# Token lists 1104 places apart instead of 1024, and the first output-projection weights asked for in the last recurrence chunk

**Profiler page.** How to read it: one execution, slowest core, us unless ns; L and a number is a source line. 1 busy time by engine, 2 the same in 40 slices (tenths; PEclk the granted TensorE clock), 3 DMA queues, 4 the chain that set the end, 5 groups by cost and what they waited for, 6 DMA issues and landing times. The chain is left out here.

```text
span 2986.7 us, 50653 instructions
## 1 busy us (share of the span) xinstructions
PE 2700.3 (90%) x19900; PEld 2544.1 (85%) x19900; DVE 1101.4 (37%) x2456; ACT 655.4 (22%) x1239; POOL 518.1 (17%) x749
## 2 busy tenths in 40 slices
PE   8998899789997898982999999999999999999980
PEld 7885687378887888982999999999999999999980
DVE  2108522457763404362223232322323323333328
ACT  3118512323332213220111111111111111111111
POOL 0000000434430000043121212112121121121114
PEclk9999999789998999986999999999999999999995
DMA  7110252000003010144978888888888999999977
GB/s 250 34 29 15 74 188 70 12 20 20 19 12 134 18 58 12 58 58 148 327 251 291 304 293 305 297 306 300 307 292 311 320 315 319 322 317 318 323 253 274
DMA packets 348098, 565.56 MB, mean 189 GB/s; under 512 B 40848, under 2 KB 125200, under 8 KB 347984
## 3 DMA queue, kind: packets, MB, share of 16 engines
q1 hardware_dynamic: 328656, 521.54, 51.2%
q0 software_dynamic: 19360, 42.87, 4.6%
HBM read 505.49 MB, written 58.87 MB: 189 GB/s over the span
## 5 line engine op out<-in xcount | busy, mean ns | idle before, releaser
L2422 PE MATMUL experts_up<-experts_xs,g_pieces 128*128 128x144 f32 (+2 forms) x8192 | 1014.3, 287 | 52.7 <-DVE experts_xs L2319 52.7
L2422 PEld LDWEIGHTS experts_up<-experts_xs,g_pieces 128*128 128x128 f32 x8192 | 1011.3, 196 | 53.2 <-issue 53.2
L2274 POOL DMA_INDIRECT experts_x<-h_rows,experts_index x198 | 192.0, 970 | 1054.1 <-DVE experts_xs L2319 999.2
L2445 PE MATMUL experts_down<-experts_hs,g_across 128*128 128x144 f32 (+2 forms) x3072 | 374.7, 284 | 0.0
L2445 PEld LDWEIGHTS experts_down<-experts_hs,g_across 128*128 128x128 f32 x3072 | 371.7, 191 | 0.0
L2381 DVE TENSOR_SCALAR experts_glu<-experts_up,experts_bias 128x176 f32<-128x176 f32 x256 | 101.8, 398 | 648.4 <-PE experts_up L2422 648.4
L2299 ACT ACTIVATE experts_sig<-experts_glu 128x352 f32<-128x352 f32 x128 | 63.6, 497 | 939.7 <-DVE experts_lin L2383 939.7
L2306 ACT ACTIVATE experts_yT<-experts_down,experts_bias 128x176 f32<-128x176 f32 x256 | 104.4, 408 | 361.5 <-PE experts_down L2445 291.1
L2372 DVE COPY experts_bias<-g_bias 128x24 f32 x32 | 5.8, 182 | 373.9 <-ACT experts_yT L2306 373.9
L2434 PE MATMUL experts_down<-experts_hs,g_across 128*128 128x144 f32 (+2 forms) x1024 | 128.4, 284 | 0.0
L2434 PEld LDWEIGHTS experts_down<-experts_hs,g_across 128*128 128x128 f32 x1024 | 125.4, 191 | 0.0
(11 more groups left out here) (417 smaller groups left out, 4039.9 us busy)
## 6 DMA issues: line engine op xcount, KB each, us to landing
g_pieces<-in_w_dram SPq DMA_DIRECT2D x132, 2048.0 KB, 8.2
g_across<-in_w_dram SPq DMA_DIRECT2D x64, 2048.0 KB, 9.7
y_rows<-experts_y SPq DMA_DIRECT2D x132, 192.0 KB, 3.8
y_rows<-rkv_empty SPq DMA_DIRECT2D x33, 512.0 KB, 5.7
g_across<-in_w_ckv_dram SPq DMA_DIRECT2D x8, 1024.0 KB, 10.0
h_raw<-in_w_in_dram SPq DMA_DIRECT2D x15, 512.0 KB, 4.2
m_u<-in_x_dram SPq DMA_DIRECT2D x8, 512.0 KB, 9.7
g_across<-in_w_in_dram SPq DMA_DIRECT2D x8, 512.0 KB, 3.9
```

The source lines that it names most:

```text
L2274: pool.indirect_dma_start(x[:, g, :], None, quarters, bass.IndirectOffsetOnAxis(ap=index[:, 1, g:g + 1], axis=0)).then_inc(x_in, 16)
L2422: ins = pe.matmul(up[:, u % 4, l * N:l * N + w], raw[c][:, k, at:at + 255:2], xs[:, k, 0:w], start=(k == 0), stop=(k == 7), skip_group_che ...
L2445: ins = pe.matmul(down[:, n % 4, 0:w], raw[4 + n // 4][:, k, (n % 4) * P:(n % 4 + 1) * P], hs[:, k, 0:w], start=(k == 0), stop=(k == 7), s ...
```

**Starting point.**

- time, median of 3 runs: 2985.23 us (2981.04 to 2988.23)
- profiled execution, its own time: 2988.34 us
- its span: 2986.7 us
- granted TensorE clock, mean: 0.948 of full speed
- TensorE matmul busy: 2700.3 us (90%)
- VectorE busy: 1101.4 us (37%)
- ScalarE busy: 655.4 us (22%)
- GpSimd busy: 518.1 us (17%)

**Task.**

```python
x = x + concat([y_rwkv, y_diff]) @ w_out            # recurrence and attention heads, one output projection
x = x + cross_attention(rms_norm(x), rms_norm(mem)) # 256 memory tokens, output projection w_co
x = x + moe_ffn(rms_norm(x))                        # 4 of 32 experts for each token
out = rms_norm(x)

# inside moe_ffn
logits = h @ w_router + b_router
top_vals, top_idx = top_k(logits, 4)                # 1024 x 4 assignments
order = argsort(top_idx.reshape(-1))                # the tokens of each expert, in a list
hid = x_pad[tok] @ w1[e] + b1[e]                    # rows gathered by the list of expert e
y = clamped_swiglu(hid) @ w2[e] + b2[e]
```

**Patch.** The lists in `row_token` begin `PITCH` = 1104 places apart (4,416 bytes) instead of 1024 (4,096 bytes). SyncE issues the first two parts of `w_out` at the end of its block in `rwkv_chunks`, once the values of the last chunk have been copied out of `u`, into the quarter of `u` that held them. For that, `u` is made at the outermost level; the residual `x` and the weight buffers, once tensors of their own, are now views of it.

```diff
-def rwkv_chunks(nc, u, a, sig, kkn, fall, masks, outputs, gate, C):
+def rwkv_chunks(nc, u, a, sig, kkn, fall, masks, outputs, gate, C, next_w, next_raw, next_in):
...
                 relay(0, True)
                 with sp.Fori(0, NCH - 1) as i:
                     relay(i + 1, False)
+
+                sp.wait_ge(ahead_act.sem, ahead_act.value("v", NCH - 1))
+                for c in range(2):
+                    load_column_part(sp, next_w, next_raw, next_in, c, 256)
...
-def project_and_norm(nc, name, lhs, w, x, gain, C, load, high, low, raw, next_w, next_raw, next_in):
+def project_and_norm(nc, name, lhs, w, x, gain, C, load, high, low, raw, w_in, next_w, next_raw, next_in):
...
-        w_in = [S.sem(f"w_in{c}") for c in range(2)]
...
                 def part(c):
-                    if c >= 2:
-                        sp.wait_ge(dve_steps.sem, dve_steps.value(f"w{c - 2}"))
-                    sp.dma_start(raw[:, c % 2], w[:, c * COLS:(c + 1) * COLS].rearrange("(k p) n -> p k n", p=P)).then_inc(w_in[c % 2], 16)
-                part(0)
-                part(1)
+                    sp.wait_ge(dve_steps.sem, dve_steps.value(f"w{c - 2}"))
+                    load_column_part(sp, w, raw, w_in, c, COLS)
                 sp.dma_start(gains[:], row_to_all(gain)).then_inc(gain_in, 16)
...
-LISTED = -(-(NE * T_ALL + SLOTS) // P) * P
+PITCH = T_ALL + 80
+LISTED = -(-(NE * PITCH + SLOTS) // P) * P
...
-                dve.scalar_tensor_tensor(column[:, 1:2], column[:, 0:1], float(T_ALL), column[:, 1:2], ALU.mult, ALU.add).then_inc(*dve_steps.step("source"))
+                dve.scalar_tensor_tensor(column[:, 1:2], column[:, 0:1], float(PITCH), column[:, 1:2], ALU.mult, ALU.add).then_inc(*dve_steps.step("source"))
...
-                pool.iota(room[:], pattern=[[T_ALL, NE]], base=0, channel_multiplier=0,
+                pool.iota(room[:], pattern=[[PITCH, NE]], base=0, channel_multiplier=0,
...
+        u = G.sb("u", [P, 12, 1024])
+        x = u[:, 0:8, :].rearrange("p a n -> p (a n)")
+        held = u[:, 8:12, :].rearrange("p (j a) n -> p j (a n)", j=2).rearrange("p j (k n) -> p j k n", n=256)
+        w_out_in = [G.sem(f"w_out_in{j}") for j in range(2)]
...
-            u = M.sb("u", [P, 12, 1024])
...
-                rwkv_chunks(nc, u, a, sig, kkn, fall, masks, u[:, 4:8, :], yT, C)
+                rwkv_chunks(nc, u, a, sig, kkn, fall, masks, u[:, 4:8, :], yT, C, I["w_out"][0], held, w_out_in)
...
-        x = G.sb("x", [P, 8 * 1024])
...
-        raw = W.sb("raw", [P, 2, 8, 256])
+        raw = held
```

More of the change, by code:

```diff
@@ L2590, in build @@
         recycle(nc)
-        x = G.sb("x", [P, 8 * 1024])
         W = scope(nc, top, "held")
-        raw = W.sb("raw", [P, 2, 8, 256])
+        raw = held
         first_raw = raw[:, 0].rearrange("p k n -> p (k n)").rearrange("p (j k n) -> p j k n", j=2, k=8)
-        w_out_in, q_in, w_co_in = ([W.sem(f"{n}{j}") for j in range(2)] for n in ("w_out_in", "q_in", "w_co_in"))
+        q_in, w_co_in = ([W.sem(f"{n}{j}") for j in range(2)] for n in ("q_in", "w_co_in"))
         with ExitStack() as c:
@@ L2599, in build @@
             project_and_norm(nc, "w_out", across, I["w_out"][0], x, I["norm_cross_g"][0], C, load=I["x"][0], high=high, low=low,
-                             raw=raw, next_w=I["w_cq"][0], next_raw=first_raw, next_in=q_in)
+                             raw=raw, w_in=w_out_in, next_w=I["w_cq"][0], next_raw=first_raw, next_in=q_in)
             S = scope(nc, c, "cr")
```

**After the run.** The kernel now needs 0.9% less time.

The changed kernel takes 2961.3 us (median of 5 runs, 2949.33 to 2962.2) beside 2985.07 us before (5 runs, 2981.04 to 2988.23): ratio 0.991, 95% interval 0.9896 to 0.9924, or 23 to 31 us less.

The account below looks back on a forecast made before the run. The prediction saw TensorE standing still at two seams, awaiting output-projection weights and the scatters before the expert stage. Gains of 4 + 22 + 2 = 28 us, 27 with a little left, took 2985 to 2958 us, range 2951 to 2976.

Parts of the forecast that it names:

- early weights: Between last recurrence chunk and output projection: first weights requested during that chunk are ready, so product moves up about 4 us.
- drain of the scatters: GpSimd's idle time before the expert stage: writes queue at a shared 4,096-byte offset; spreading cuts 24 us to some 2.
- four-byte writes wherever they land: Rival for GpSimd's wait after the last scatter: addresses do not matter; only 4 us come, time 2981 us.
- transfers held up before the drain: Routing stage, ahead of GpSimd's idle time: DMA transfers held up by the queued writes give back perhaps 2 us more.
- tiles of x: Output projection: these loads are issued earlier too, so they should not become the new wait; no size given.
- the one taken off: A little idle time left behind the last scatter lowers the summed gain from 28 to 27 us.
- way to a slower kernel: Scatters before the expert stage: spread writes touch more places, finishing in 40 us instead of 24; 2997 us; slower 0.03.

**Why the prediction was right.**

**What the time came from.** The main cause is the pitch. With the pitch alone the kernel took 2963.6 us instead of 2983.5 (ratio 0.9929, 0.9906 to 0.9952); with the early weights alone 2977.0 us (0.9975, 0.9961 to 0.9989). The product of the two ratios, 0.990, is close to that of the whole change, 0.991. Of the 27.0 us between the two profiles 23.2 belong to the pitch: 19.94 behind the last scatter and 3.22 before it.

**The drain of the scatters.** The prediction took GpSimd's 24.22 us of idle time behind the last scatter for writes that queue because all lists start at one offset of every 4,096 bytes. It gave this three chances in four, and 22 us to the pitch. The mechanism holds as far as addresses go: GpSimd's idle time is 24.22 us with a pitch of 4,096 bytes, 32.31 with 8,192, 4.28 with 4,160 and 4.28 with 4,416. That rules out the rival that it belongs to four-byte writes wherever they land. The size was a little off: this idle time, the drain, fell by 19.94 us, since 4.28 us stay, the barrier behind the scatters included, and not 2. What in the memory the shared offset collides on, no run here showed. Nor do the runs say whether a shorter distance than 4,096 bytes would collide too, as none was run; that all lists fill at about one pace was assumed and not counted. The Trainium skill ("DMA: Bandwidth & Descriptors", section "Latency and other measured facts") reports slower copies of 16 KiB rows where the rows lie a large power of two apart, 164 GB/s at 2 MiB and 103 at 4 MiB beside 207 at 512 KiB, and that 4 KiB of padding brought the full rate back at 4 MiB where 192 bytes did not. Here, with scattered words, the sizes are others: lists 4 KiB apart already cost 20 us, and 64 bytes more between them cured it, so the measurement decides.

**How the drain could be told from the profile before.** GpSimd stood idle and the DMA engines had nothing on record: not one packet between 1362 and 1374 us of the profile before, and with the old pitch and early weights not one between 1336 and 1360 us, while GpSimd waited for its scatters. An idle engine in the DMA view is thus no proof that a transfer has landed. The Trainium skill ("DMA: Bandwidth & Descriptors", section "Two DMAs through the same engine are not ordered") says that the read and the write side of an engine are separate queues; writes outstanding behind finished records agree with that, but no run here looks into the queue. A sign that pointed to the scatters ahead of time came earlier: DMA engines marked full that moved only 9 to 41 GB/s in the routing stage, where a row store after the change runs at some 400. It shows that transfers were held up; that the addresses did it was shown by the runs with other pitches.

**The transfers held up before the drain.** The prediction gave 2 us to transfers held up ahead of the last scatter; they were worth 3.2. GpSimd's wait of 3.57 us for a row store went, and the last scatter is issued 6.51 us earlier, 3.29 of them brought along from the output projection. With the pitch alone, too, the last scatter came 146.69 us behind the first product with `w_co`, instead of 149.91 before.

**The early weights.** The prediction gave 4 us, the whole wait for the first transfer of `w_out`. TensorE's idle time ahead of the stage fell by 4.2 us (14.07 to 9.88). The transfer is now issued at 867.42 us, right behind the last transfer that the recurrence itself makes (866.84 us, before 866.21), and from that one to the first activation cast it is 38.0 us before and after, so the early transfer costs the last chunk nothing. The tiles of x, loaded for the residual, did not become a new wait, as the prediction said: VectorE's sums wait for products (54.7 us), as before (54.5). Of the gain 3.29 us were still there at the cross-attention's output projection.

**The sum.** The prediction added 4 us for the weights, 22 for the drain and 2 for the held-up transfers and took one off, 27 us; the two profiles differ by 27.0. That it fits so closely is luck: the terms of the drain and of the held-up transfers erred by 2 and 1 us in opposite directions, and the 22 already left 2 us standing in the drain, so the one taken off for a rest there counted it twice. The median moved by 23.8 us, to 2961.3 beside a forecast of 2958. The execution profiled before, at 2988.34 us, lay 3.3 us above its median, and the runs of the changed kernel spread over 13 us, so these 3 us carry no message.

**The way to a slower kernel.** The prediction's rival, that writes spread over more places drain more slowly, in 40 us, did not happen; the drain became much longer, 32.31 us, only where the lists kept a shared offset at twice the distance.

**What to carry to other kernels.**

Where many small writes go to lists, rows or bins that fill in step, do not let these begin a large power of two apart (4,096 and 8,192 bytes here): 64 bytes of displacement brought back the 20 us that the shared offset had cost. Look for it where DMA engines are full at a few tens of GB/s, and where an engine waits on a semaphore of a scatter though the DMA view is empty. At a barrier between stages, ask for the first weights of the next stage as soon as a buffer of the last one is dead, and check that the transfers of the last stage's own loop are over by then.

**What the runs showed of the hardware.**

A large part of the spread between runs of one kernel sits in the recurrence and comes with TensorE's granted clock. The stretch of 640 to 710 us there (columns: stretch, length, then busy time and instructions of PE, PEld, DVE, ACT and POOL, granted clock, DMA share, GB/s), first of the changed kernel:

```profile
640.00:710.00 70.00, 65.24 (x508) 60.80 (x506) 48.08 (x92) 24.78 (x47) 23.55 (x40) 0.90 0.10 20
```

and of the same kernel with the old pitch of 1024, whose code in this stretch is the same:

```profile
640.00:710.00 70.00, 67.20 (x571) 62.95 (x571) 49.75 (x96) 26.28 (x48) 31.92 (x59) 1.00 0.10 22
```

At 0.90, a mixture of the two levels of 1.2 and 2.4 GHz, TensorE did 508 products in these 70 us, at the full clock 571. In every chunk SyncE passes part of the data through DRAM; from the first of these transfers in the second chunk to that in the third it was 44.5 us (621.35 to 665.87) in the slower execution, and 35.7 us (622.88 to 658.61) in the other. In the ten microseconds from 640 TensorE was busy for 7.07 us at 0.64, and for 8.91 us at 1.00. The second execution therefore reached the output projection 7.7 us sooner (first activation cast at 897.16 beside 904.88 us), with no cause in the code. That is nearly twice the 4.2 us that the early weights took away; a change of that size is read from the wait that it removes. The recurrence is not the only such place: in the run with lists 4,160 bytes apart another 4.9 us fell between that cast and the first product with `w_co`.
